# A Fourier mixer that transforms half of the positions of each block of 256 and fills the mirrored half by copies

## The chip, the cores and the metric

The kernel is one program that runs on all 8 cores of one Trainium2 chip, with no traffic between the cores. Cores 0 and 4 each compute one latent sample of 1024 positions; the other six cores share the 16 context prompts of 256 positions, up to four of them side by side as 1024 positions. All cores run the same instructions; what differs is in their inputs (tables, masks, weights of a mask). The time is the device time of the slowest core, in microseconds. The kernel before has a median of 1311.54 us over 3 runs (1310.16 to 1312.99).

## The reference, cut to what matters

The model has two layers. The change lies in the mixer of layer 1, which follows its first feed-forward block (`ffn(2)` in the kernel) and precedes its second (`ffn(3)`):

```python
def fourier_mix(h, w_out):
    bsz, t, _ = h.shape
    hg = h.astype(jnp.float32).reshape(bsz, t, FOURIER_GROUPS, D_MODEL // FOURIER_GROUPS)
    f = jnp.fft.fft2(hg, axes=(1, 3), norm='ortho').real
    return f.reshape(bsz, t, D_MODEL).astype(h.dtype) @ w_out

# in the trunk, for l == 1:
hh = modulate(rms_norm(x, g[1]), mod[:, 3], mod[:, 4])
y = fourier_mix(hh, prm['w_out_c'][l // 2])
x = x + mod[:, 5][:, None, :] * y
hh = modulate(rms_norm(x, g[2]), mod[:, 6], mod[:, 7])
```

There are 4 channel groups of 256 channels. For a sample the transform over positions has length 1024, for a prompt length 256. `mod` is a product of the conditioning vector with `w_ada[l]` (1024 by 9216); the kernel computes it in 18 slabs of 512 columns for each layer. The slabs (1,15), (1,12) and (1,13) give part of the scale and the shift that the norm after this mixer needs.

## The kernel before

Activations are kept with channels on the partitions: X (f32) and H (bf16, the normalised and modulated input) are 8 chunks of 128 channels by 1024 positions, worked on in two halves of 512 positions (`tk(0)`, `tk(1)`). Each engine has its program written out by hand, in order, and engines meet only at counting semaphores (`q.wait_ge(s_x, n)`). A wait that stands ahead of an instruction holds everything behind it on that engine.

PSUM is eight banks PS[0..7] of 512 f32 columns; PP[i] is the pair PS[2i], PS[2i+1]. Weights stream through RING, four slots of 1 MB, by DMAs that GpSimd issues in a fixed order, each when the former content of its slot has been given up (`given_up`): for an ada slab that is the matmul of the slab. WD holds the down-projection weights of a feed-forward block; in the mixer its memory holds the two position tables CT (cosine) and STt (sine), which SyncE loads once the down projection of `ffn(2)` has read its last weights (`s_dn` 48). HID's memory holds AB, the result of the channel transform.

Mixer 1 in TensorE's order (`mixer1`, L780):

- `channel(n)`, L746, n = 0 to 15: for 128 positions and two groups, four matmuls of 258 columns that give, for each group, 128 cosine and 128 sine channel frequencies and the one middle frequency. ScalarE or VectorE copies each into AB; the three PSUM pairs go round, so channel n waits for the copy of n - 3. The first eight need positions 0 to 511, the last eight positions 512 to 1023, whose H comes from VectorE's `normed` (8 multiplications) and ScalarE's `hmod` (8 activations).
- Between channel 7 and channel 8 stand the three slabs of ADA_FOU, `ada` (L389): 32 matmuls of one column each; the next one waits until VectorE has added the former to MOD.
- `middle(tb)`, L774: the middle frequency of the four groups for one half of the positions, 8 matmuls of 512 columns whose weights are 97 columns read with a step of 9 elements.
- `position(tb, g)`, L764: the transform over positions of one group and one half of the positions, 8 matmuls of 512 columns against CT into PS[2i] and 8 against STt into PS[2i+1]. ScalarE copies the sine part (ODD), VectorE then writes sum and difference into H, the channel pair of mirrored frequencies. ScalarE writes the middle frequencies as one row of H for each group.
- `out_proj(1)`, L493, with `out_block` (L471): 16 blocks (half t, chunk d) of 8 matmuls of 512 columns. Half 0 waits only for half 0 of the positions, half 1 for half 1. VectorE adds each block to X, ScalarE squares it, and TensorE sums the squares (`ss`) behind later blocks.

`ffn(3)` follows and keeps TensorE busy to the end.

## Time and profile before

| | us |
|---|---|
| median of 3 runs | 1311.54 |
| profiled execution, device time | 1314.1 |
| its span, core 0, the slowest | 1312.6 |
| shortest span of a core | 1298.3 |
| TensorE busy (share of the span) | 1201.5 (92%) |
| VectorE busy | 558.4 (43%) |
| ScalarE busy | 417.3 (32%) |

The device time is the span of the slowest core and 1.5 us around it. Busy shares are of one execution and of the slowest core. TensorE's clock has two levels here, 2.4 GHz (granted 1.00) and 1.2 GHz (granted 0.50); a stretch in between shows their mean. A matmul's own duration in the trace is longer than its pace: matmuls of 512 columns last 379 ns and follow each other every 216 ns at 2.4 GHz, so pieces are best read from start to start.

### The profile page before, as it was taken

The numbers are of one execution on the slowest core, as the hardware profiler recorded it, in microseconds if no ns is written. First come the engines' busy times: TensorE is split into PE (matmuls) and PEld (weight loads), VectorE is DVE, ScalarE is ACT, GpSimd is POOL, SyncE is SP. The second block draws the span as 40 slices with busy tenths as digits, with TensorE's granted clock in tenths as the row PEclk, the third lists the DMA queues.
The fourth block names the chain that finished last, engine by engine and source line by source line (L and its number), as shares of the span: only waits on it lengthen the run. The fifth ranks groups of instructions, "written<-read, shape, count | busy, mean of one in ns | idle before, by whom it ended". The sixth has DMA issues, their size and how long they took to land.

```text
span 1312.6 us, 17367 instructions; the slowest of 8 cores (1298.3 to 1312.6 us)
## 1 busy us (share of the span) xinstructions
PE 1201.5 (92%) x6301; PEld 561.8 (43%) x6414; DVE 558.4 (43%) x841; ACT 417.3 (32%) x597; POOL 118.7 (9%) x170
## 2 busy tenths in 40 slices
PE   1599999998797589999899999999996999999998
PEld 1244444443343244444344444444444444444444
DVE  1133321345985665355536434445644253422111
ACT  3351111237775865411111341111133254111100
POOL 1001000011352000001100001100000000010000
PEclk8799999999898889999999999999998999999999
DMA  9969966414424268579981059897316235893011
GB/s 182 201 108 161 172 113 109 85 13 96 109 49 80 66 117 155 93 137 153 170 153 30 0 101 157 157 172 141 68 25 170 56 70 95 156 145 64 17 56 57
DMA packets 27938, 139.75 MB, mean 106 GB/s; under 512 B 5072, under 2 KB 5328, under 8 KB 15952
## 3 DMA queue, kind: packets, MB, share of 16 engines
q0 software_dynamic: 22096, 121.12, 53.5%
q1 hardware_dynamic: 5760, 17.52, 4.0%
q8 instruction: 53, 0.87, 0.3%
q14 instruction: 29, 0.24, 0.1%
HBM read 251.33 MB, written 8.40 MB: 198 GB/s over the span
## 4 chain that ended last, share of the span: by engine, by line
PE 80%; DMA 9%; ACT 4%; DVE 3%; issue 3%; POOL 0%; DVEq 0%; ACTq 0%; SPq 0%; POOLq 0%
PE pp L386 44%; PE pp L460 23%; DMA RING<-wgu 5%; PE pp L489 4%; DMA RING<-wada 2%; PE pp L770 2%; DMA WD<-stab 2%; ACT SCR L832 2%; PE pp L650 1%; PE pp L627 1%; PE pp L559 1%; PE pp L633 1%; PE pp L538 1%; PE pp L513 1%; ACT L832 1%
## 5 line engine op out<-in xcount | busy, mean ns | idle before, releaser
L386 PE MATMUL pp<-H,RING 128*128 128x512 bf16 x2821 | 632.9, 383 | 20.2 <-DMA RING<-wgu 9.2
L386 PEld LDWEIGHTS pp<-H,RING 128*128 128x128 bf16 x2880 | 282.8, 99 | 361.9 <-issue 34.3
L832 ACT ACTIVATE SCR<-pp 128x512 f32<-128x512 f32 (+1 forms) x226 | 150.5, 668 | 525.9 <-PE pp L386 473.0
L460 PE MATMUL pp<-HID,WD 128*128 128x512 bf16 x1378 | 303.8, 379 | 1.7
L1075 DVE TENSOR_TENSOR HID<-SCR,pp 128x512 bf16<-128x512 f32 x176 | 121.0, 687 | 364.1 <-PE pp L386 363.8
L460 PEld LDWEIGHTS pp<-HID,WD 128*128 128x128 bf16 x1408 | 137.2, 98 | 164.2
L1078 DVE SCALAR_TENSOR_TENSOR X<-pp,COEF,X 128x512 f32<-128x512 f32 x96 | 71.9, 751 | 215.6 <-PE pp L460 191.5
L832 ACT ACTIVATE SCR<-X 128x512 bf16<-128x512 f32 (+1 forms) x96 | 58.8, 625 | 212.6 <-DVE X L1078 183.1
L1078 DVE SCALAR_TENSOR_TENSOR SCR<-RING,SCF,SCR 128x512 f32<-128x512 bf16 x133 | 99.6, 749 | 8.7 <-DVE SCR L1078 0.5
L832 ACT ACTIVATE H<-SCR,MOD,COEF 128x512 bf16<-128x512 f32 x96 | 71.4, 805 | 19.9 <-DVE MOD L1075 13.9
L1075 DVE TENSOR_TENSOR SCR<-X,SCR 128x512 f32<-128x512 f32 x96 | 62.2, 686 | 19.7 <-ACT SCR L832 18.1
L1536 POOL DMA_DIRECT2D RING<-wgu x44 | 23.5, 534 | 393.9 <-PE pp L386 254.9
L396 PE MATMUL pp<-SC,RING 128*128 128x1 bf16 x544 | 16.3, 164 | 39.5 <-DMA RING<-wada 31.6
L1536 POOL DMA_DIRECT2D RING<-wada x36 | 20.0, 557 | 313.9 <-PE pp L386 230.9
L627 PE MATMUL pp<-RING,SB 128*128 128x256 bf16 (+1 forms) x160 | 25.1, 290 | 23.5 <-DVE HID L1360 12.2
L1075 DVE TENSOR_TENSOR SCR<-SCR 128x512 f32<-128x512 f32 (+1 forms) x61 | 41.9, 686 | 4.9 <-ACT SCR L832 2.5
L489 PE MATMUL pp<-H,RING 128*128 128x512 bf16 x158 | 39.3, 379 | 0.2
L650 PE MATMUL pp<-SCR,HID 128*128 128x256 bf16 (+1 forms) x224 | 34.3, 283 | 0.3 <-DVE HID L1075 0.3
L1546 POOL DMA_DIRECT2D WD<-wdn x44 | 23.5, 539 | 118.6 <-PE pp L460 76.1
L396 PEld LDWEIGHTS pp<-SC,RING 128*128 128x128 bf16 x544 | 15.9, 98 | 42.5 <-issue 41.0
L832 ACT ACT_TABLE_LOAD x22 | 28.2, 1283 | 17.6 <-PE pp L386 5.6
L559 PE MATMUL pp<-H,RING 128*128 128x512 bf16 x124 | 31.4, 390 | 0.4
(108 smaller groups left out, 643.9 us busy)
## 6 DMA issues: line engine op xcount, KB each, us to landing
RING<-wgu POOLq DMA_DIRECT2D x44, 1024.0 KB, 13.7
RING<-wada POOLq DMA_DIRECT2D x36, 1024.0 KB, 10.3
WD<-wdn POOLq DMA_DIRECT2D x44, 512.0 KB, 15.7
RING<-win POOLq DMA_DIRECT2D x5, 1024.0 KB, 8.1
X<-xin SPq DMA_DIRECT2D x2, 2048.0 KB, 15.4
RING<-wout POOLq DMA_DIRECT2D x4, 1024.0 KB, 11.3
yout<-X SPq DMA_DIRECT2D x16, 256.0 KB, 2.0
RING<-btab POOLq DMA_DIRECT2D x4, 896.0 KB, 8.0
```

Source lines behind the costliest of these rows:

```text
L386: ins = e.matmul(out, wv[:, k, cols], H[:, k, tk(t)], start=k == 0, stop=k == 7)
L396: ins = e.matmul(PS[ADA_PS.get((l, s), 7)][:, cc:cc + 1], w[:, k, cc * 128:(cc + 1) * 128], SC[:, k:k + 1], start=k == 0, stop=k == 7)
L460: ins = e.matmul(PS[4 + g % 2], WD[:, f, d * 128:(d + 1) * 128], HID[:, f, tk(t)], start=f == 0, stop=f == NF - 1)
L489: ins = e.matmul(PS[OUT_PS[o]], w[:, k, (d % 4) * 128:(d % 4) * 128 + 128], mixed_rows(l, k, t), start=k == 0, stop=k == 7)
L559: ins = e.matmul(PS[QK_PP[u] * 2 + half], w[:, k, c0:c0 + 128], H[:, k, tk(t)], start=k == 0, stop=k == 7)
L627: e.matmul(S[:, h, a, cols], SB2[:, own, :], tb[:, h, var, e0 + cols.start:e0 + cols.stop], start=a == 0 and i == 0, stop=False)
L650: ins = e.matmul(PS[4 + ci % 2][:, h * 256 + cols.start:h * 256 + cols.stop], Vz[:, jt, j, h * 64:h * 64 + 128], EB[n % 3][:, h, a, cols], ...
L770: ins = e.matmul(PP[i % 2][:, tk(part)], AB[:, tt, g, part * 128:(part + 1) * 128], tab[:, tt, tk(tb)], start=tt == 0, stop=tt == 7)
L832: return e.activation(out=out, in_=in_, func=func, **kw)
L1075: return e.tensor_tensor(out=out, in0=in0, in1=in1, op=op)
L1078: return e.scalar_tensor_tensor(out=out, in0=in0, scalar=scalar, in1=in1, op0=op0, op1=op1)
L1536: e.dma_start(out=dst, in_=src).then_inc(s_ring[s], 16)
```

## The change

Three things change together.

1. **Half of the positions of each block.** The transform over positions is now computed for 516 columns instead of 1024: positions 0 to 127 of each block of 256 (512 columns), and position 128 of each block (4 columns, "quarter points"). The tables have 516 columns. `position(g)` runs once for a group, not twice. `quarter_points` computes the four extra columns for all groups, cosine and sine, in 64 matmuls of 4 columns; `middle` has 8 more of 4 columns.
2. **The mirrored half.** Positions 129 to 255 of each block are filled by symmetry: position k of one frequency equals the mirrored position of the mirrored frequency. For a prompt the mirror image lies in the same block; for a sample it lies in block 3 - b, read backwards. Both are covered by one formula with two mask columns `flip`, which are (1, 0) for a sample and (0, 1) for a prompt: ScalarE writes FLT = mask0 times the half row (`flipped`), VectorE writes mask1 times the half row plus FLT with its blocks in reverse order, at descending positions (`mirrored`). The middle frequency goes the same way through MID and MIDT, and is copied to H as one row of 1024 for each group (`middle_row`).
3. **Order.** The slab (1,12) goes behind channel 11 and (1,13) behind `position(0)`; `middle` waits for the cosine table and `quarter_points` for the sine table alone. Since a half t of the positions (two blocks) needs every position's mirror, the output projection no longer has a half that is ready early: `out_first` computes chunks 0 to 3 of half 0 in four PSUM banks, for groups 0 to 2 first (24 matmuls) and for group 3 last (8 matmuls).

```diff
-OUT_PS = [o % 4 if o < 8 else 4 + o % 2 for o in range(32)]
+OUT_PS = [o % 4 if o < 8 else 4 + o % 2 for o in range(16)] + [0, 1, 5, 7, 4, 0, 1, 5] + [4, 5] * 4
...
-    ctab_d = din("ctab", [128, 8, 1024], BF16)
-    stab_d = din("stab", [128, 8, 1024], BF16)
+    ctab_d = din("ctab", [128, 8, 516], BF16)
+    stab_d = din("stab", [128, 8, 516], BF16)
...
+        def out_first():
+
+            filled(("out", 1, 0))
+            q.wait_ge(s_fx, 2)
+            q.wait_ge(s_fcd, NFD + 6)
+            q.wait_ge(s_adad, ADA_N[ADA_FOU[-1]] + 1)
+            w = slab(("out", 1, 0))
+            for d in range(4):
+                for g in range(3):
+                    q.wait_ge(s_mir, 2 * g + 2)
+                    q.wait_ge(s_fmid, 4 + g)
+                    for k in (g, 4 + g):
+                        e.matmul(PS[OUT_PS[16 + d]], w[:, k, d * 128:d * 128 + 128], mixed_rows(1, k, 0), start=k == 0, stop=False)
+            q.wait_ge(s_mir, 8)
+            q.wait_ge(s_fmid, 7)
+            for d in range(4):
+                e.matmul(PS[OUT_PS[16 + d]], w[:, 3, d * 128:d * 128 + 128], mixed_rows(1, 3, 0), start=False, stop=False)
+                e.matmul(PS[OUT_PS[16 + d]], w[:, 7, d * 128:d * 128 + 128], mixed_rows(1, 7, 0), start=False, stop=True).then_inc(s_om, 1)
...
             q.wait_ge(s_rs, 2 * b1 + 1)
-            for ls in ADA_FOU:
-                ada(*ls)
-            for n in range(8, 16):
+            ada(*ADA_FOU[0])
+            for n in range(8, 12):
                 channel(n)
-            q.wait_ge(s_ft, 32)
+            ada(*ADA_FOU[1])
+            for n in range(12, 16):
+                channel(n)
             q.wait_ge(s_fcd, NFD)
             q.wait_ge(s_fca, NFA)
-            q.wait_ge(s_adad, ADA_N[ADA_FOU[-1]] + 1)
-            for tb in range(2):
-                middle(tb)
-                for g in range(4):
-                    position(tb, g)
+            q.wait_ge(s_ft[0], 16)
+            middle()
+            q.wait_ge(s_ft[1], 16)
+            quarter_points()
+            position(0)
+            ada(*ADA_FOU[2])
+            for g in range(1, 4):
+                position(g)
             out_proj(1)
...
+        def odd(g):
+            q.wait_ge(s_fm, 19 + g)
+            if g >= 2:
+                q.wait_ge(s_fcd, NFD + 2 * (g - 1))
+            act(ODD[g % 2], PP[g % 2][:, 512:1024], AF.Identity).then_inc(s_odd, 1)
+
+        def flipped(g):
+            for i in range(2):
+                q.wait_ge(s_fcd, NFD + 2 * g + i + 1)
+                if g >= 2:
+                    q.wait_ge(s_mir, 2 * (g - 2) + i + 1)
+                act(FLT[2 * (g % 2) + i][:, :, 1:128], blocks(H[:, g + 4 * i, :])[:, :, 1:128], AF.Identity,
+                    scale=par("flip")).then_inc(s_flt, 1)
+
+        def middle_row(g):
+            q.wait_ge(s_midm, 1)
+            q.wait_ge(s_fx, 2)
+            q.wait_ge(s_mir, 2 * g + 2)
+            act(H[32 * g:32 * g + 1, 4 + g, :], MID[32 * g:32 * g + 1, :], AF.Identity).then_inc(s_fmid, 1)
...
+            for g in range(4):
+                odd(g)
+                if g > 0:
+                    middle_row(g - 1)
+                flipped(g)
+            middle_row(3)
             out_proj(1)
...
+            for g in range(4):
+                q.wait_ge(s_odd, g + 2)
+                even, odd = PP[g % 2][:, 0:512], ODD[g % 2]
+                tt_(blocks(H[:, g, :])[:, :, 0:128], blocks(even), blocks(odd), ALU.add).then_inc(s_fcd, 1)
+                tt_(blocks(H[:, 4 + g, :])[:, :, 0:128], blocks(even), blocks(odd), ALU.subtract).then_inc(s_fcd, 1)
+                for i in range(2):
+                    q.wait_ge(s_fcd, NFD + 2 * g + i + 1)
+                    q.wait_ge(s_flt, 2 * g + i + 1)
+                    stt(mirrored(H[:, g + 4 * (1 - i), :]), blocks(H[:, g + 4 * i, :])[:, :, 1:128], par("flip", 1),
+                        FLT[2 * (g % 2) + i][:, ::-1, 1:128], ALU.mult, ALU.add).then_inc(s_mir, 1)
+                if g == 0:
+                    ada(*ADA_FOU[2])
             out_proj(1)
```

TensorE's order from channel 8 to the start of the output projection, in the kernel before (L396 is `ada`, L760 `channel`, L777 `middle`, L770 `position`, L489 `out_block`):

```order
L396 MATMUL pp<-SC,RING 128x1 x96
L760 MATMUL pp<-SCR,H 128x258 x32
L777 MATMUL pp<-WD,HID 97x512 x8
L770 MATMUL pp<-WD,HID 128x512 x64
L777 MATMUL pp<-WD,HID 97x512 x8
L770 MATMUL pp<-WD,HID 128x512 x64
L489 MATMUL pp<-H,RING 128x512 x24
```

The same place in the changed kernel (L409 is `ada`, L796 `channel`, L803 and L805 `middle`, L814 `quarter_points`, L824 `position`, L517 to L522 `out_first`):

```order
L409 MATMUL pp<-SC,RING 128x1 x32
L796 MATMUL pp<-SCR,H 128x258 x16
L409 MATMUL pp<-SC,RING 128x1 x32
L796 MATMUL pp<-SCR,H 128x258 x16
L803 MATMUL pp<-WD,HID 97x512 x8
L805 MATMUL pp<-WD,HID 97x4 x8
L814 MATMUL pp<-WD,HID 128x4 x64
L824 MATMUL pp<-WD,HID 128x512 x16
L409 MATMUL pp<-SC,RING 128x1 x32
L824 MATMUL pp<-WD,HID 128x512 x48
L517 MATMUL pp<-H,RING 128x512 x24
```

Two of the three slabs have moved down, 72 matmuls of 512 columns have gone, and 72 of 4 columns have come.

VectorE between channel 7 and the output projection, in the kernel before (HID is AB here, MOD takes a slab's result):

```order
L1075 TENSOR_TENSOR SCR<-X,SCR 128x512 x8
L1075 TENSOR_TENSOR MOD<-pp,PAR 128x4
L1078 SCALAR_TENSOR_TENSOR COEF<-MOD,PAR 128x8
L1075 TENSOR_TENSOR MOD<-pp,PAR 128x4 x2
L1500 CAST HID<-pp 128x2x258 x6
L1075 TENSOR_TENSOR H<-pp,SCR 128x512 x16
```

The same in the changed kernel (the first SCALAR_TENSOR_TENSOR into HID mirrors the middle frequencies, those into H mirror the groups):

```order
L1148 TENSOR_TENSOR MOD<-pp,PAR 128x4
L1151 SCALAR_TENSOR_TENSOR COEF<-MOD,PAR 128x8
L1588 CAST HID<-pp 128x2x258 x4
L1148 TENSOR_TENSOR MOD<-pp,PAR 128x4
L1588 CAST HID<-pp 128x2x258 x2
L1151 SCALAR_TENSOR_TENSOR HID<-HID,PAR 97x4x127
L1148 TENSOR_TENSOR H<-pp,HID 128x16 x2
L1148 TENSOR_TENSOR H<-pp,SCR 128x4x128 x2
L1151 SCALAR_TENSOR_TENSOR H<-H,PAR,HID 128x4x127 x2
L1148 TENSOR_TENSOR MOD<-pp,PAR 128x4
L1148 TENSOR_TENSOR H<-pp,SCR 128x4x128 x2
L1151 SCALAR_TENSOR_TENSOR H<-H,PAR,HID 128x4x127 x2
```

Each group keeps its sum and difference and has two mirroring instructions behind them; there are four groups now where there were eight half groups.

## Rows read from the trace of the kernel before

**Rows 1.** The page's chain that ended last, share of the span by engine

```profile
PE 80%; DMA 9%; ACT 4%; DVE 3%; issue 3%; POOL 0%; DVEq 0%; ACTq 0%; SPq 0%; POOLq 0%
```

**Rows 2.** Cores: span and mean granted TensorE clock

```profile
core 0: 1312.6 us, clock 0.967
core 1: 1300.2 us, clock 0.982
```

**Rows 3.** Timeline of TensorE, core 0, mixer 1: start us, length us, what, idle before

```profile
997.59 0.94 PE L396 MATMUL pp<-SC,RING 128*128 128x1 bf16 x32
1003.43 0.99 PE L396 MATMUL pp<-SC,RING 128*128 128x1 bf16 x32 [4.90 <-DVE MOD L1075]
1004.84 0.99 PE L396 MATMUL pp<-SC,RING 128*128 128x1 bf16 x32 [0.42 <-DVE MOD L1075]
1005.69 5.48 PE L760 MATMUL pp<-SCR,H 128*128 128x258 bf16 x32
1016.12 3.44 PE L777 MATMUL pp<-WD,HID 128*97 128x512 bf16 x8 [4.94 <-DMA WD<-stab]
...
1033.20 1.89 PE L777 MATMUL pp<-WD,HID 128*97 128x512 bf16 x8
1034.93 13.98 PE L770 MATMUL pp<-WD,HID 128*128 128x512 bf16 x63
1048.74 5.34 PE L489 MATMUL pp<-H,RING 128*128 128x512 bf16 x23
...
1079.53 1.67 PE L386 MATMUL pp<-H,RING 128*128 128x512 bf16 x7
```

**Rows 4.** DMA issues of 992 to 1012 us: count, KB each, median us to landing

```profile
WD<-ctab SPq DMA_DIRECT2D x1, 2048.0 KB, 9.9
WD<-stab SPq DMA_DIRECT2D x1, 2048.0 KB, 22.1
```

**Rows 5.** Timeline of SyncE's DMA issues, core 0

```profile
993.21 0.34 SPq L1660 DMA_DIRECT2D WD<-ctab  x1
```

**Rows 6.** Timeline of ScalarE, core 0, mixer 1

```profile
998.78 5.75 ACT L832 ACTIVATE H<-SCR,MOD,COEF 128x512 bf16<-128x512 f32 x8
...
1049.06 0.60 ACT L832 ACTIVATE SCR<-pp 128x512 f32<-128x512 f32 x1 [2.86 <-PE pp L770]
```

**Rows 7.** Timeline of VectorE, core 0, mixer 1

```profile
1003.40 0.17 DVE L1078 SCALAR_TENSOR_TENSOR COEF<-MOD,PAR 128x8 f32<-128x8 f32 x1
...
1011.28 0.70 DVE L1500 CAST HID<-pp 128x516 bf16<-128x516 f32 x1 [0.42 <-PE pp L760]
...
1049.76 1.29 DVE L1075 TENSOR_TENSOR H<-pp,SCR 128x512 bf16<-128x512 f32 x2 [2.17 <-ACT SCR L832]
```

**Rows 8.** Windows, core 0: PE, PEld, DVE, ACT, POOL busy, granted clock, DMA share, GB/s

```profile
1000.00:1002.00 2.00, 0.00 (x0) 0.00 (x0) 1.97 (x4) 2.00 (x4) 0.00 (x0) 1.00 1.01 295
1004.00:1006.00 2.00, 1.58 (x50) 1.46 (x48) 0.22 (x2) 0.54 (x1) 0.53 (x1) 0.50 0.97 213
1008.00:1010.00 2.00, 2.00 (x15) 1.40 (x12) 1.77 (x3) 0.29 (x1) 0.00 (x0) 0.77 0.98 221
```

**Rows 9.** TensorE's weight loads of `middle` with the engine otherwise idle, core 0

```profile
1017.07 0.27 PEld L777 LDWEIGHTS pp<-WD,HID 128*97 128x97 bf16 x1 [0.15 <-issue]
```

**Rows 10.** Groups of instructions by form: count, busy us, mean ns, idle before

```profile
L1078 DVE SCALAR_TENSOR_TENSOR SCR<-RING,SCF,SCR 128x512 f32<-128x512 bf16 x133 | 99.6, 749 | 8.7 <-DVE SCR L1078 0.5
...
L1078 DVE SCALAR_TENSOR_TENSOR WD<-HID,PAR,WD 128x1020 f32<-128x1020 f32 x2 | 3.2, 1612 | 0.1
...
L832 ACT ACTIVATE SCR<-X 128x512 f32<-128x512 f32 x48 | 30.2, 630 | 180.5 <-DVE X L1078 160.4 <-DVE SCR L1075 20.1
...
L832 ACT ACTIVATE SCR<-SCR 128x1024 f32<-128x1024 f32 x8 | 8.5, 1056 | 0.7
...
L832 ACT ACTIVATE HID<-HID,SM 128x1024 f32<-128x1024 f32 x4 | 4.3, 1134 | 0.0
```

**Rows 11.** Core 1, timeline of TensorE at the start of `middle`

```profile
1005.11 2.03 PE L777 MATMUL pp<-WD,HID 128*97 128x512 bf16 x8 [1.16 <-DVE HID L1500]
```

More of the change, by code:

```diff
@@ L273, in build @@
     ODD = SG
-    CT, STt = view(wdr, 0, [8, 1024], BF16), view(wdr, 16, [8, 1024], BF16)
+    MID, MIDT = view(hid, 20, [T], BF16), view(hid, 22, [4, 128], BF16)
+    FLT = [view(hid, 24 + i, [4, 128], BF16) for i in range(4)]
+    ODDX = view(hid, 28, [16], F32)
+    CT, STt = view(wdr, 0, [8, 516], BF16), view(wdr, 9, [8, 516], BF16)
     CS1 = view(scr, 22, [4, 2, 258], BF16)
@@ L484, in out_block @@
                     q.wait_ge(s_ox, d - 3)
+            elif l == 1 and t == 0:
+                if d >= 5:
+                    q.wait_ge(s_ox, o - 3)
             else:
@@ L762, in channel, with middle, quarter_points, position @@
             ins.then_inc(s_fm, 1)
[L764 to L767 removed]
+        def middle():
+            for tt in range(8):
+                e.matmul(PS[6][0:97, :], ABM[:, tt, 256:256 + 96 * 9 + 1:9], CT[:, tt, 0:512], start=tt == 0, stop=tt == 7)
+            for tt in range(8):
+                ins = e.matmul(PS[5][0:97, 0:4], ABM[:, tt, 256:256 + 96 * 9 + 1:9], CT[:, tt, 512:516], start=tt == 0, stop=tt == 7)
+            ins.then_inc(s_fm, 1)
+        def quarter_points():
+            for part, tab in enumerate((CT, STt)):
+                for g in range(4):
+                    c0 = part * 16 + g * 4
+                    for tt in range(8):
+                        ins = e.matmul(PS[4][:, c0:c0 + 4], AB[:, tt, g, part * 128:(part + 1) * 128], tab[:, tt, 512:516],
+                                       start=tt == 0, stop=tt == 7)
+            ins.then_inc(s_fm, 1)
+        def position(g):
+            if g >= 2:
+                q.wait_ge(s_fcd, NFD + 2 * (g - 1))
             for part, tab in enumerate((CT, STt)):
                 for tt in range(8):
[L770 removed]
+                    ins = e.matmul(PP[g % 2][:, tk(part)], AB[:, tt, g, part * 128:(part + 1) * 128], tab[:, tt, 0:512],
                                    start=tt == 0, stop=tt == 7)
[L772 to L777 removed]
             ins.then_inc(s_fm, 1)
@@ L1045, in mixer1 @@
             channel(14)
-            for tb in range(2):
-                for g in range(4):
-                    position(tb, g)
-                middle(tb)
+            middle()
+            q.wait_ge(s_fm, 18)
+            act(ODDX, PS[4][:, 16:32], AF.Identity).then_inc(s_odd, 1)
+            for g in range(4):
[4 more added lines that the diff above has]
+            middle_row(3)
             out_proj(1)
@@ L1658, in sp_program @@
         q.wait_ge(s_dn, 48)
-        for out, d in ((CT, ctab_d), (STt, stab_d)):
-            e.dma_start(out=out, in_=d).then_inc(s_ft, 16)
+        e.dma_start(out=CT, in_=ctab_d).then_inc(s_ft[0], 16)
+        e.dma_start(out=STt, in_=stab_d).then_inc(s_ft[1], 16)
         for t in range(2):
@@ L1706, in _consts @@
     t = np.arange(1024, dtype=np.float64)
+    order = np.concatenate([np.arange(128) + 256 * i for i in range(4)] + [128 + 256 * np.arange(4)])
     b = 2 * np.pi * (np.outer(t, t) % 1024) / 1024.0
```

80 lines of the change are left out of this document (42 added, 38 removed).

## The prediction, made before the changed kernel ran

> **What bounds the kernel now.** I read the chain that ended last first. It lies on TensorE for 80% of the span and on DMA for 9% [rows 1], so what is taken from TensorE's own work counts in full, unless another engine becomes late. Next the cores: core 0 sets the time, 12.4 us behind core 1 [rows 2]. Both run the same instructions, so I work on core 0. Then TensorE's timeline through mixer 1 [rows 3]. The reader is to see three stretches there. First, from the end of slab (1,15) to the start of `middle`, TensorE mostly waits: 4.90 us for the next slab, whose predecessor VectorE adds only after its 8 normalisations, then 32 channel matmuls in 5.5 us, then 4.94 us for the sine table. Second, from 1016.12 to 1048.74, it is dense: 32.6 us of `middle` and `position`. Third, from 1048.74 to 1079.53, 30.8 us of output projection, dense too.
>
> The two tables are 2 MB each, issued at 993.2 us [rows 5]; the cosine table lands 9.9 us after its issue and the sine table 22.1 us after [rows 4], while DMA is full (share 0.97 to 1.01) in the windows read [rows 8].
>
> **The stretch up to `middle`.** Slab (1,12) now stands behind channel 11. Channels 8 to 11 need the first four chunks of `hmod`. ScalarE makes 8 in 5.75 us from 998.78 [rows 6], 0.72 each, so channel 8 may start at 998.78 + 4 x 0.72 = 1001.7, where before channels began at 1005.69 [rows 3]. The clock falls during this idle stretch: it is 1.00 in 1000 to 1002 with TensorE idle since 998.5, 0.50 in 1004 to 1006, and full again only within 1008 to 1010 [rows 8]. At 1.2 GHz four matmuls of 258 columns take 4 x 0.215 = 0.86 us (twice 258 columns over 2.4 GHz, an estimate that the pace of 0.43 us for 512 columns, 3.44/8 in the first `middle` [rows 3], bears out).
>
> Channels 8, 9, 10 run at 1001.7 to 1004.3. Channel 11 waits for the copy of 8; VectorE comes to it behind the slab's addition, after 1003.6 [rows 7], and has it at 1004.3. So 11 ends at 1005.2, the slab takes 1.0 us (0.99 [rows 3]), and channels 12 to 15 take 4 x 0.86 = 3.4 us: to 1009.6 with the slab's handover included (1005.2 + 1.0 + 3.4), about a microsecond less if the clock comes back by 1007. VectorE's last copy takes 0.70 [rows 7]. `middle` can start at 1009.3 to 1010.4; I take 1010.0.
>
> The tables must be there by then. Both together are now 2.1 MB, as much as the cosine table alone, which landed at 993.2 + 9.9 = 1003.1 against the same neighbours. So they should both be in around 1003 to 1005, at least 4 us early, and the wait of 4.94 us goes without a successor but the copy of channel 15. Core 1 shows this other limit already: its `middle` waited 1.16 us, for the copy and not for a table [rows 11]. Gain of the stretch: 1016.12 - 1010.0 = 6.1 us (5.7 to 6.8).
>
> **`middle` and `position`.** At 2.4 GHz a group of 16 matmuls takes (1048.74 - 1034.93)/4 = 3.45 us, and `middle` 1.73 us (1034.93 - 1033.20) [rows 3]. New sum:
>
> - `middle`, 8 matmuls of 512 columns: 1.7.
> - its 8 matmuls of 4 columns. Their weights are the strided 97 columns, whose load lasts 0.27 us [rows 9] and is not hidden behind 4 columns. Between the pace of ada's matmuls below and 0.27 each this is 0.2 to 2.2 us; I take 0.15 each, 1.2.
> - `quarter_points`, 64 matmuls of 4 columns. The nearest row is a slab: 32 matmuls of one column in 0.94 us [rows 3], 0.029 each, so 1.9. As an upper end, one at 0.1 us each would be 6.4.
> - four groups: 4 x 3.45 = 13.8.
> - slab (1,13) between groups 0 and 1: 0.85 (1005.69 - 1004.84).
>
> That is 19.4 us against 32.6: a gain of 13.2 us, of which 13.8 from half the positions, 1.7 from one `middle` and 1.7 from the first `middle` no longer running at 1.2 GHz, less 4.0 for what is added.
>
> A rule of the Trainium skill speaks on the strided load: "TensorE: Matmul & The Clock Gate", section "Weight-path perf modes", says that the fast weight load is taken only with 128 weight columns, and its section on LDWEIGHTS gives columns over 1.2 GHz, by which 97 columns would be an estimated 0.08 us, and the 8 small matmuls 0.65 us where I take 1.2. Rows 9 agree that these loads are slow (0.27 us).
>
> **The wait at the output projection.** This is what the change adds. Before, half 0 was ready when half 1 was being transformed, so TensorE went through at 1048.74 without a gap [rows 3]. Now all of H hangs on group 3. Counting from TensorE's start of `out_first`: ScalarE's copy of the sine part starts 0.32 later (1049.06 against 1048.74) and ends at 0.92 [rows 3, 6]. Behind it stands `middle_row(2)`, 1024 elements of one partition, 1.06 by the nearest row (1.13 at most) [rows 10]; it ends at 1.9. TensorE has done its first four matmuls (groups 0 and 1) at 0.86 and needs that row for group 2: a stall of 1.0 us. Then 20 matmuls, 4.3 us, to 6.2. Meanwhile VectorE writes sum and difference by 2.3 (1.29 for both [rows 7]), ScalarE the two flips (0.63 each by [rows 10], 0.7 with a mask) by 3.2, VectorE the two mirrors (0.75 each [rows 10]) by 4.0, ScalarE `middle_row(3)` by 5.1. The last 8 matmuls want it at 6.2: covered with 1.1 us to spare. Within a group VectorE works 1.3 + 1.5 = 2.8 and ScalarE 0.6 + 1.06 + 1.4 = 3.1 us, both under the 3.45 of TensorE, ScalarE by little. The bounds of a mirror are 0.75 and, from the slowest row of its kind, 1612/1020 x 508 = 0.8 us [rows 10]; backwards reading is in no row.
>
> The rest of the projection has the same number of matmuls and sums of squares: 30.8 us. GpSimd's load for slab (1,13)'s slot leaves some 10 us later, but its data is needed only in `ffn(3)`, 40 us on; nothing queued behind it on GpSimd is wanted before `position` ends.
>
> **Sum.** 6.1 + 13.2 - 1.0 = 18.3 us off core 0. Against the profiled execution's own 1314.1 us this gives 1295.8; that execution lies 2.6 above the median of the runs shown, and from the median it is 1311.5 - 18.3 = 1293.2 us. Core 1 loses no table wait and gains about 14, so core 0 stays slowest.
>
> **The rivals.**
>
> *ScalarE's chain is late.* The cover above is 0.35 us in a group and 1.1 us at the end. If flips take the 0.8 us of the activations with scale and bias that feed H (5.75/8 = 0.72 apart [rows 6]) and one row of 1024 takes 1.13, with a handover of 0.1 at each of four meetings, a group takes 3.6 to 4.0 instead of 3.45, and the end slips by up to 2 more. For: five dependent steps between two engines. Against: every step has a row. Price 2 to 4 us: 1296.
>
> *The small matmuls cost more, or the clock falls over them.* After channel 15 come 80 matmuls of which 72 have 4 columns, and before them an idle stretch that sends the clock to half. If it is at half through `middle` and group 0, add 1.7 and 16 x 0.216 = 3.5; if a small matmul takes 0.1 us, add 4.5. Price 4 to 7 us: 1299. For: after both idle stretches the clock was at half on core 0 [rows 8], and the first `middle` ran its 8 matmuls in 3.44 us [rows 3]. Against: the slab at 997.59 came between dense stretches and the clock was still 1.00 at 1000. The Trainium skill, "TensorE: Matmul & The Clock Gate", section "What's actually happening", says that the slow clock is the default and activity releases it; by this rule thin work is a danger here.
>
> *The tables are still late.* If the transfer goes by its 128 rows and not by its bytes, the sine table lands at 1015.3 again and `quarter_points`, due at 1010.0 + 1.7 + 1.2 = 1012.9, waits 2.4 us for it, perhaps with 1.7 more for a clock at half behind it: 1297. Against: at 213 to 295 GB/s with DMA full [rows 8] bytes are what fills it.
>
> *Slower than before: the mirrors bind.* If a mirroring instruction took x us, four groups on VectorE would end 0.7 + 4 x (1.3 + 2x) after group 0, then 1.1 for the row, instead of the 17.4 us (0.85 + 3 x 3.45 + 6.2) from there to the last 8 matmuls. To eat the whole gain this must be 35.7, so x = 3.6 us. That is the point from which the change loses; with x = 4 the time is 1315. It would need backwards access at 7 ns an element where rows give 1.6 ns at most [rows 10].
>
> That the change saves nothing because another core or DMA sets the end is not open: mixer 1 lies on TensorE's own chain in every stretch.
>
> **How the numbers follow.** Forecast 0.69; ScalarE late 0.12; small matmuls or clock 0.11; tables 0.04; mirrors bind 0.02; the last 0.02, for no change or a loss from a cause outside these, is split evenly. The forecast's own range, from the ends above (6.8 instead of 6.1, 1.0 for the strided ones, no stall; or 5.7, 1 more, a stall of 2), is 1290.5 to 1296. Upwards the first two rivals reach 1299, so I give 1290 to 1299. A measurement of this kernel tells a change of about 0.2% from none, 2.6 us; all cases but the last two are far below 1308.9. Faster 0.96, same 0.01, slower 0.03.
>
> **What would show it.** In the changed profile of core 0, against its own start of channel 0: the wait in front of channel 8 ends on ScalarE's H; `middle` starts some 17 us after channel 0 (23.1 before) and waits on VectorE's copy, not on a DMA; its first 8 matmuls are 0.216 apart; the small ones take 3 us together; `position` groups are 3.45 apart; TensorE has one gap of 1 us in `out_first`, ended by ScalarE, and none ahead of the last 8. A gap there, a DMA as the releaser, or a clock of 0.50 after `middle` began would show the rivals. If the groups are more than 3.5 apart and VectorE is busy throughout, the prices of the mirrors are wrong.

## The result, and the profile after

The changed kernel takes 1292.33 us, the median of 4 runs (1291.17 to 1293.78), against 1311.13 us of the kernel before in the same measurement (1310.16 to 1312.99). The ratio is 0.9855, with a 95% interval of 0.9838 to 0.9873: 18.8 us, or 1.45%. The forecast was 1293.2 us. In some executions of the later measurements a die ran at a lower granted clock; these are left out of every median and ratio here.

The page of the profile shows nearly the same shares as before [rows 1]; TensorE's busy time has gone down from 1201.5 to 1183.7 us, and DMA moves 2.1 MB less:

```profile
span 1289.6 us, 17394 instructions; the slowest of 8 cores (1283.6 to 1289.6 us)
...
PE 1183.7 (92%) x6302; PEld 555.0 (43%) x6414; DVE 559.7 (43%) x844; ACT 421.5 (33%) x601; POOL 118.4 (9%) x170
...
PE 80%; DMA 9%; ACT 4%; DVE 3%; issue 3%; POOL 0%; DVEq 0%; ACTq 0%; POOLq 0%
```

TensorE's timeline of core 0, which answers to [rows 3], from channel 0 to `ffn(3)` (L796 is `channel`, L409 `ada`, L803 and L805 `middle`, L814 `quarter_points`, L824 `position`, L517 to L522 `out_first`, L399 `ffn`). Columns are the start in us, the length, what ran, and in brackets the idle time before it and what ended that:

```profile
988.68 2.23 PE L796 MATMUL pp<-SCR,H 128*128 128x258 bf16 x16
...
993.29 0.94 PE L409 MATMUL pp<-SC,RING 128*128 128x1 bf16 x32
997.56 3.50 PE L796 MATMUL pp<-SCR,H 128*128 128x258 bf16 x16 [3.33 <-ACT H L884]
1000.90 0.94 PE L409 MATMUL pp<-SC,RING 128*128 128x1 bf16 x32
1001.70 2.06 PE L796 MATMUL pp<-SCR,H 128*128 128x258 bf16 x16
1004.93 2.03 PE L803 MATMUL pp<-WD,HID 128*97 128x512 bf16 x8 [1.16 <-DVE HID L1588]
1006.79 1.38 PE L805 MATMUL pp<-WD,HID 128*97 128x4 bf16 x8
1008.03 1.75 PE L814 MATMUL pp<-WD,HID 128*128 128x4 bf16 x64
1009.86 3.40 PE L824 MATMUL pp<-WD,HID 128*128 128x512 bf16 x15
1013.09 0.94 PE L409 MATMUL pp<-SC,RING 128*128 128x1 bf16 x32
1013.89 10.52 PE L824 MATMUL pp<-WD,HID 128*128 128x512 bf16 x47
1024.25 1.03 PE L517 MATMUL pp<-H,RING 128*128 128x512 bf16 x4
1026.54 4.26 PE L517 MATMUL pp<-H,RING 128*128 128x512 bf16 x19 [1.27 <-ACT H L884]
1030.64 0.38 PE L521 MATMUL pp<-H,RING 128*128 128x512 bf16 x1
...
1056.26 0.38 PE L429 MATMUL pp<-SCR,ONESB 128*128 128x512 bf16 x1 [0.20 <-ACT SCR L884]
1056.63 1.67 PE L399 MATMUL pp<-H,RING 128*128 128x512 bf16 x7
```

What the reader is to see: the wait for a table is gone, the 32 channel matmuls are split by a slab, and the waits left are for ScalarE's H (3.33 us), VectorE's copy (1.16 us) and, new, ScalarE's `middle_row(2)` inside `out_first` (1.27 us). From channel 0 to `ffn(3)` it is 1056.63 - 988.68 = 67.95 us, against 1079.53 - 992.97 = 86.56 us before, with 992.97 the start of channel 0 in the kernel before. I call this length the stage. It is the number to compare kernels by, for this reason: in every profile and on every core, what follows the stage took 233 us (232.9 to 233.4), and channel 0 began anywhere from 981 to 994 us, depending on the core and the execution; the kernels shown here are the same up to that point. Core 0's span fell by 23.0 us between the two profiles, but 4.3 of these lie ahead of channel 0, where nothing was changed. The stage accounts for 18.6.

The two tables, which answer to [rows 4], land 5.2 and 7.6 us after their issue, not 9.9 and 22.1:

```profile
WD<-ctab SPq DMA_DIRECT2D x1, 1032.0 KB, 5.2
WD<-stab SPq DMA_DIRECT2D x1, 1032.0 KB, 7.6
```

### The profile page after: what moved, and what is told of

The parts are those of the page before. It is cut to its first block, busy times and chain, and to the rows that moved or that the text cites. A ratio compares the mean times of both kernels' runs of the same rounds, so it can differ in the third digit from the quotient of the medians.

```text
span 1289.6 us, 17394 instructions; the slowest of 8 cores (1283.6 to 1289.6 us)
## 1 busy us (share of the span) xinstructions
PE 1183.7 (92%) x6302; PEld 555.0 (43%) x6414; DVE 559.7 (43%) x844; ACT 421.5 (33%) x601; POOL 118.4 (9%) x170
## 4 chain that ended last, share of the span: by engine, by line
PE 80%; DMA 9%; ACT 4%; DVE 3%; issue 3%; POOL 0%; DVEq 0%; ACTq 0%; POOLq 0%
PE pp L399 43%; PE pp L473 23%; DMA RING<-wgu 6%; PE pp L501 3%; DMA RING<-wada 2%; ACT SCR L884 2%; PE pp L686 1%; PE pp L663 1%; PE pp L824 1%; PE pp L595 1%; PE pp L574 1%; PE pp L669 1%; PE pp L549 1%; ACT H L884 1%; ACT L884 1%
## 5 line engine op out<-in xcount | busy, mean ns | idle before, releaser
L399 PE MATMUL pp<-H,RING 128*128 128x512 bf16 x2820 | 629.8, 382 | 20.4 <-DMA RING<-wgu 10.3
L399 PEld LDWEIGHTS pp<-H,RING 128*128 128x128 bf16 x2880 | 281.8, 98 | 359.9 <-issue 31.0
L1148 DVE TENSOR_TENSOR SCR<-X,SCR 128x512 f32<-128x512 f32 x96 | 62.5, 687 | 19.4 <-ACT SCR L884 17.8
L409 PE MATMUL pp<-SC,RING 128*128 128x1 bf16 x544 | 16.2, 164 | 34.8 <-DMA RING<-wada 32.2
L663 PE MATMUL pp<-RING,SB 128*128 128x256 bf16 (+1 forms) x160 | 25.2, 292 | 22.1 <-DVE HID L1434 12.2
L409 PEld LDWEIGHTS pp<-SC,RING 128*128 128x128 bf16 x544 | 16.1, 98 | 38.0 <-issue 36.2
L501 PE MATMUL pp<-H,RING 128*128 128x512 bf16 x126 | 31.9, 379 | 0.1
L595 PE MATMUL pp<-H,RING 128*128 128x512 bf16 x124 | 31.0, 386 | 0.5 <-ACT WD L884 0.2
```

The source lines that it names most:

```text
L399: ins = e.matmul(out, wv[:, k, cols], H[:, k, tk(t)], start=k == 0, stop=k == 7)
L409: ins = e.matmul(PS[ADA_PS.get((l, s), 7)][:, cc:cc + 1], w[:, k, cc * 128:(cc + 1) * 128], SC[:, k:k + 1], start=k == 0, stop=k == 7)
L501: ins = e.matmul(PS[OUT_PS[o]], w[:, k, (d % 4) * 128:(d % 4) * 128 + 128], mixed_rows(l, k, t), start=k == 0, stop=k == 7)
L595: ins = e.matmul(PS[QK_PP[u] * 2 + half], w[:, k, c0:c0 + 128], H[:, k, tk(t)], start=k == 0, stop=k == 7)
L663: e.matmul(S[:, h, a, cols], SB2[:, own, :], tb[:, h, var, e0 + cols.start:e0 + cols.stop], start=a == 0 and i == 0, stop=False)
L1148: return e.tensor_tensor(out=out, in0=in0, in1=in1, op=op)
```

## What the stage is on all 8 cores

Stage lengths by core, each from the timeline of that core (us). The third column is where `middle` starts, counted from channel 0.

| kernel | stage, cores 0 to 7 | start of `middle` |
|---|---|---|
| before | 86.56 81.32 81.35 86.71 86.20 81.54 81.47 86.27 | 19.3 to 19.5, or 22.7 to 23.2 |
| after | 67.95 67.92 71.17 67.94 69.46 68.14 71.11 68.00 | 16.1 to 17.8 |
| after, second profile | 69.32 67.89 71.18 67.93 67.96 67.96 67.84 71.19 | 16.0 to 17.8 |
| after, third profile | 71.15 67.97 67.75 71.23 67.94 69.34 69.32 67.94 | 16.0 to 17.8 |

Two things stand in this table that one core's timeline doesn't show. Before, four cores of eight waited 4.7 to 5.0 us for the sine table and four didn't wait at all. After, most cores take 67.9 us, but 3 or 4 of 8 take 69.3 to 71.2.

The first: in each of the pairs (0,1), (2,3), (4,5), (6,7) it is the core whose channel 0 comes later that waits. Core 1, the early one of its pair, had its sine table 16.4 us after issue, where core 0 had it after 22.1. The same order of landing times held in every pair of the three kernels here that load full tables, 12 of 12 (the late core 20.9 to 22.5 us, the early one 15.3 to 18.6). The Trainium skill says in "HBM Reference", section "Specifications (TRN2)", that the two cores of a domain share their memory bandwidth. The 12 pairs fit that, but that sharing is the cause is not shown: no run here switched one core of a pair off. The late cores are also those that set the time. That is why a gain of 5 us on half of the cores counted in full.

The second is TensorE's clock. Core 2 of the changed kernel in windows of 2 us (busy time of PE, PEld, DVE, ACT, POOL, then the granted clock, the DMA share and GB/s):

```profile
core 2: us, PE busy (x) PEld busy (x) DVE busy (x) ACT busy (x) POOL busy (x), PEclk, DMA share, GB/s
...
998.00:1000.00 2.00, 2.00 (x27) 1.48 (x24) 0.59 (x2) 0.57 (x1) 0.53 (x1) 0.50 0.83 172
...
1004.00:1006.00 2.00, 2.00 (x13) 2.00 (x13) 0.00 (x0) 0.00 (x0) 0.00 (x0) 1.00 0.99 205
1006.00:1008.00 2.00, 2.00 (x68) 1.88 (x69) 0.10 (x1) 1.39 (x4) 0.00 (x0) 1.00 0.57 119
1008.00:1010.00 2.00, 2.00 (x8) 0.76 (x7) 0.86 (x3) 0.18 (x1) 0.00 (x0) 0.64 0.00 0
1010.00:1012.00 2.00, 2.00 (x6) 0.72 (x5) 0.00 (x0) 0.00 (x0) 0.00 (x0) 0.51 0.03 8
```

The clock has come back to 1.00 for `middle`, then the 72 small matmuls run, from 1004.9 to 1007.8 (the 13 of the first of these two windows hold the last of `middle`'s 512 columns too; TensorE counts as fully busy). Within the window from 1008, when group 0 is already dense work, it falls to 1.2 GHz again. So core 2 loses time at two places: 1.6 us because the first fall lasts longer (its `middle` starts at 17.8 instead of 16.25) and 1.7 us by the second fall. In three profiles of the changed kernel the second fall is there on 10 of 24 cores. The two falls are not independent: on 6 of the 24 cores the first lasts some 6.8 us instead of 3.4, and all 6 have the second; of the other 18 it is on 4.

## Experiments

The experiments were measured in three later jobs, in which the kernel before took 1313.7, 1314.9 and 1312.6 us. The changed kernel ran again in the second and the third, with 1295.5 and 1293.6. So medians are compared by their ratio to the kernel before, and stages directly. Where a variant differs from the changed kernel by less than 5 us, the intervals of their ratios overlap: there it is the stages that show the difference.

**The order of the slabs alone** (on the kernel before, with its full tables and full transform):

```diff
-            for ls in ADA_FOU:
-                ada(*ls)
-            for n in range(8, 16):
+            ada(*ADA_FOU[0])
+            for n in range(8, 12):
                 channel(n)
+            ada(*ADA_FOU[1])
+            for n in range(12, 16):
+                channel(n)
...
+                    position(tb, 0)
+                    ada(*ADA_FOU[2])
```

> The kernel before with one part of the change alone: slab (1,12) behind channel 11 and slab (1,13) behind the first position group; full transform, full tables. Theory (TensorE's own work and the table wait share the gain): on the slowest core the sine table, 22.1 us after its issue, still sets the start of `middle`, so the channels finish earlier only to wait longer. Two loads of 1 MB into RING leave later, so the table may land 0 to 3 us sooner; 0.85 us of slab (1,13) comes onto the dense stretch. Median 1308 to 1312 us. Rival (the order of the slabs is a gain of its own): `middle` starts 4 to 6 us earlier, median 1305 to 1307 us.

The edit also moves VectorE's additions of these slabs to the same places. Measured: 1314.73 us, ratio 1.0008 (0.9997 to 1.0020): nothing gained. TensorE on core 0 got its channels done 3.3 us earlier and waited longer, 8.08 us instead of 4.94. The clock was then at half for `middle` and the first 2 us of group 0 (16 matmuls in 4.2 us):

```profile
1003.89 2.06 PE L760 MATMUL pp<-SCR,H 128*128 128x258 bf16 x16
1014.03 3.71 PE L777 MATMUL pp<-WD,HID 128*97 128x512 bf16 x8 [8.08 <-DMA WD<-stab]
```

The table landed 21.9 us after issue against 22.1: the later RING loads did not help it. The order is no gain of its own; the wait takes all of it on the late cores. Their stages are 86.9 to 88.6 us against 86.2 to 86.7 in the kernel before, for the slab that has come onto the dense stretch and the clock; the early cores gain 0.4 to 1.5 us, which the time of the slowest core doesn't show. The small forecast gain did not come either.

**The slabs together, in the changed kernel:**

```diff
-            ada(*ADA_FOU[0])
-            for n in range(8, 12):
-                channel(n)
-            ada(*ADA_FOU[1])
-            for n in range(12, 16):
+            for ls in ADA_FOU:
+                ada(*ls)
+            for n in range(8, 16):
                 channel(n)
...
             position(0)
-            ada(*ADA_FOU[2])
```

> The changed kernel with its three slabs together ahead of channel 8, as before the change. Theory: from the end of slab (1,15) to channel 8 it takes 7.2 us as before the change instead of 3.3, the channels then run to `middle` in 6.4 us instead of 7.4, and the dense stretch is 0.85 us shorter: plus 2 us, median about 1294.5 us (1293.5 to 1296). Rival (the order carries the whole 6.1 us of the first stretch): plus 5 to 6 us, 1297 to 1298 us.

Measured: 1296.53 us, ratio 0.9873 (0.9856 to 0.9891); stages of 70.3 us on five cores and 72.9 on three. Against 67.95 that is 2.4 us, where 2 had been expected. `middle` starts 19.4 us after channel 0 on the five and still waits for the copy, not for a table. The clock is at half for some 7 us around the channels on these five and for 10 on the three, where it is 3.4 on most cores of the changed kernel:

```profile
994.94 0.99 PE L409 MATMUL pp<-SC,RING 128*128 128x1 bf16 x32 [4.90 <-DVE MOD L1145]
...
1003.91 2.03 PE L803 MATMUL pp<-WD,HID 128*97 128x512 bf16 x8 [1.16 <-DVE HID L1581]
```

So the order is worth 2.4 us once the tables are small, and nothing to the slowest core before.

**Full-size tables, in the changed kernel** (the same work; zeros behind the columns in use):

```diff
-    ctab_d = din("ctab", [128, 8, 516], BF16)
-    stab_d = din("stab", [128, 8, 516], BF16)
+    ctab_d = din("ctab", [128, 8, 1024], BF16)
+    stab_d = din("stab", [128, 8, 1024], BF16)
```

> The changed kernel, but both tables are transferred at their former size of 2 MB each, with zeros behind the 516 columns that are used; the work on all engines is the same. Theory: table bytes are what made the wait of 4.94 us, but with two RING loads now leaving later the sine table should land 17 to 20 us after its issue, against 19.1 us at which `quarter_points` wants it: plus 0 to 3 us, median 1292 to 1295 us. Rival (the smaller tables carry the gain of the first stretch): TensorE waits 5 us or more for a table, 1297 us or more. Second rival (transfer time goes by rows, not bytes): the landing is the same 5.2 and 7.6 us after issue as in the changed kernel.

Measured: 1300.77 us, ratio 0.9903 (0.9887 to 0.9918). The cost is that of the first rival, not the theory's 0 to 3 us, though the wait alone is shorter than the 5 us it named. Four cores, again the late ones of the pairs, take 73.5 to 73.9 us for the stage and the other four 67.7 to 68.0, as in the changed kernel. The late cores waited 3.0 to 4.0 us for the sine table, and then had their clock at half for most of group 0; core 0:

```profile
1012.74 1.83 PE L814 MATMUL pp<-WD,HID 128*128 128x4 bf16 x64 [3.04 <-DMA WD<-stab]
1014.81 3.62 PE L824 MATMUL pp<-WD,HID 128*128 128x512 bf16 x8 [0.24 <-issue]
```

The DMA issues of the same kernel, KB each and the median us from issue to landing:

```profile
WD<-stab SPq DMA_DIRECT2D x1, 2048.0 KB, 21.8
```

Eight matmuls of 512 columns in some 3.4 us are 0.43 apart, the pace of 1.2 GHz. The table's bytes are worth 5.5 to 6.0 us on the late cores: the wait itself and 2 to 3 for what the clock does behind it. That the landing goes by rows is excluded: twice the bytes in the same 128 rows took 21.8 instead of 7.6 us.

**Every mirroring instruction twice:**

```diff
+                    q.wait_ge(s_mx, 2 * g + i - 1)
+                    stt(MIR2[i], blocks(H[:, g + 4 * i, :])[:, :, 1:128], par("flip", 1),
+                        FLT[2 * (g % 2) + i][:, ::-1, 1:128], ALU.mult, ALU.add).then_inc(s_mx, 1)
                     stt(mirrored(H[:, g + 4 * (1 - i), :]), blocks(H[:, g + 4 * i, :])[:, :, 1:128], par("flip", 1),
```

> The changed kernel with every mirroring instruction of VectorE done twice, the first time into a buffer that nothing reads: 8 more instructions of some 0.72 us. Theory (the chain through ScalarE and VectorE is covered by TensorE's 3.45 us a group, with about 1 us to spare at the end): a group takes VectorE 1.3 + 4 x 0.72 = 4.2 us and some 0.4 of handovers, so it becomes the bound: the last row is ready at 0.9 + 4 x 4.6 + 1.1 = 20.4 us after group 0, against 17.6 us now: plus 2 to 4 us, median 1294 to 1296 us, with TensorE waiting ahead of the last 8 matmuls of `out_first`. Rival (mirrors are far off the path): within 0.5 us of the changed kernel, 1292 us. Rival (they already bind): plus 5.8 us, 1298 us.

Measured: stages of 71.7 to 71.8 us on five cores, 3.8 more than in the changed kernel, and 73.2 and 75.3 on the others; 1299.78 us, ratio 0.9897 (0.9880 to 0.9915). The median lies above the expected one by more than the stage explains; in its profile two cores reached channel 0 at 993 us, which may be a part of that. VectorE's groups are 4.6 to 4.8 us apart, the 4.6 of the forecast (VectorE's timeline on core 1, with the lines between left out; each line is the sum and the difference of one group):

```profile
1016.93 1.28 DVE L1150 TENSOR_TENSOR H<-pp,SCR 128x512 bf16<-128x512 f32 x2
...
1021.52 1.28 DVE L1150 TENSOR_TENSOR H<-pp,SCR 128x512 bf16<-128x512 f32 x2
...
1026.31 1.28 DVE L1150 TENSOR_TENSOR H<-pp,SCR 128x512 bf16<-128x512 f32 x2
```

TensorE's wait in `out_first` grew to 3.3 to 3.8 us on all cores; it came ahead of group 2's first matmul, not ahead of the last 8 as I had expected. So in the changed kernel the mirrors are covered, and with twice as many the chain through ScalarE and VectorE, at 4.6 us and more a group, is the bound in place of TensorE's 3.45. Where between the two it starts to bind was not measured.

**The slabs in the gap:** all three ahead of channel 8, but (1,12) and (1,13) with PSUM columns of their own, so they run while TensorE waits for H.

```diff
-ADA_PS = {(0, 11): 4, (0, 14): 5}
+ADA_PS = {(0, 11): 4, (0, 14): 5, (1, 12): 6, (1, 13): 6}
+ADA_C0 = {(1, 13): 4}
...
-            q.wait_ge(s_adad, n)
+            if (l, s) not in ADA_FOU[1:]:
+                q.wait_ge(s_adad, n)
```

> The changed kernel with all three slabs ahead of channel 8 again, but with their own PSUM columns, so that (1,12) and (1,13) run in the 3.3 us in which TensorE waits for H, without waiting for VectorE; VectorE adds them to MOD behind the copy of channel 11. Theory: 0.9 us of slab (1,12) leaves the channels' stretch and 0.8 us of slab (1,13) the dense one, and nothing else moves, since the two RING loads that now leave earlier meet tables that land 8 us before they are wanted: minus 1.7 us from channel 0 to `ffn(3)`, 66.3 us, median 1290.6 us. Rival (VectorE's copies bound the channels): only 0.8 us is gained. Rival (earlier RING loads push the tables out): no gain or a loss, with TensorE waiting for a table. If TensorE's clock falls because the engine is idle, a gap of 1.4 us instead of 3.3 may also leave the clock at full, which would be another 1 to 2 us.

Measured: stages of 66.25 to 66.6 us on seven cores and 68.1 on one; 1293.53 us, ratio 0.9838 (0.9824 to 0.9852). The stage is 1.5 us shorter, against 1.7 expected. The wait for H is 1.73 us instead of 3.33 (TensorE's timeline, core 0, channels 8 to 15):

```profile
993.03 5.53 PE L799 MATMUL pp<-SCR,H 128*128 128x258 bf16 x32 [1.73 <-ACT H L884]
```

Yet the clock fell all the same (0.50 for about 3 us around channel 8 on every core). A second fall came on one core of 8. The median of the changed kernel in the same job is 1295.46 us, ratio 0.9863 (0.9843 to 0.9882).

> The changed kernel again, to be compared on the same chip with the three that follow: median 1292.3 us, and from the start of channel 0 to the start of `ffn(3)` 67.95 us on every core.

As expected in the stage on 5 cores, with a clock of 0.50 in group 0 on the three others; on those the stage is 69.3 to 71.2, so the 67.95 on every core did not come. The median lay 3.1 us above the first measurement's, as the kernel before did by 3.7.

**`out_first` by groups:** 16 matmuls of groups 0 and 1, then group 2, then group 3.

```diff
-            for d in range(4):
-                for g in range(3):
+            for g, d in [(g, d) for gs in ((0, 1), (2,)) for d in range(4) for g in gs]:
```

> The changed kernel with `out_first` in another order: groups 0 and 1 for all four chunks first (16 matmuls, 3.45 us), then group 2 (8), then group 3 (8). Theory: the stall of 1.27 us behind the first four matmuls is a wait for `middle_row(2)`, which is ready 2.2 us after the start; with 16 matmuls ahead of it the wait goes, and what is next is `middle_row(3)`, ready at 5.4 us against 5.2: minus 1.0 to 1.1 us, 66.9 us from channel 0 to `ffn(3)`, median 1291.2 us. Rival: the group 3 chain is the bound and the stall only moves behind the 24 matmuls: no gain.

Measured: 67.0 us on six cores and 70.2 to 70.3 on two, 0.93 less than the changed kernel in either case; 1293.83 us, ratio 0.9842 (0.9829 to 0.9855), where 1291.2 had been expected. The 1.27 us wait is gone, and 0.3 us is left between the 24 matmuls and the last 8 (TensorE's timeline, core 0): 1021.18 + 24 x 0.216 = 1026.36, against 1026.66:

```profile
1021.18 5.34 PE L516 MATMUL pp<-H,RING 128*128 128x512 bf16 x23
1026.66 0.38 PE L520 MATMUL pp<-H,RING 128*128 128x512 bf16 x1
```

**Both:** the edits of the two kernels above in one kernel, run twice, the second time beside the changed kernel again.

> Both of the two above. Theory: they lie in different places and add up: minus 2.7 us, 65.2 us from channel 0 to `ffn(3)`, median 1289.6 us. Rival (they share a resource): the sum is less than the parts.

> The kernel of b3 again, to settle on one chip whether it is ahead of the changed kernel: from channel 0 to `ffn(3)` 65.4 to 65.8 us on every core, median 2 to 4 us under the changed kernel in the same job, since it also has fewer cores whose clock falls a second time. What could hide it: channel 0 starts at 982 to 994 us by core and execution, whatever the kernel.

> The changed kernel beside b3 on the same chip: 67.9 us from channel 0 to `ffn(3)` on 5 of 8 cores and 69.3 to 71.2 on the others, and a median of about 1292 to 1295 us.

Measured: stages of 65.3 to 65.8 us on 16 cores of 16 in two profiles, 2.2 to 2.6 under the usual 67.9 of the changed kernel, and no second fall of the clock on any. The medians were 1293.95 us (ratio 0.9836, 0.9823 to 0.9849) beside 1295.46, and then 1289.97 us (0.9829, 0.9814 to 0.9843) beside 1293.59 (0.9857, 0.9837 to 0.9877). Twice it is ahead of the changed kernel, by 1.5 and 3.6 us in the medians and by 0.0027 and 0.0028 in the ratios, and the ratios' intervals still overlap a little. That the stage is shorter is shown; how much of it the slowest core keeps is not settled. The changed kernel's third profile has four cores at 67.8 to 68.0 us and four at 69.3 to 71.2, one more than expected.

**Fillers:** `b3` with 11 dense matmuls more, 3 between the slabs, 4 in the wait for H, 4 in the wait for the last copy.

```diff
             ada(*ADA_FOU[1])
+            fill(3)
             ada(*ADA_FOU[2])
+            fill(4)
...
+            fill(4, 7)
```

> The kernel of b3 (slabs in the gap, `out_first` by groups) with 11 matmuls of 504 columns more whose result nothing reads: 3 between slabs (1,12) and (1,13), 4 behind (1,13), where TensorE waits 1.7 us for H, and 4 behind channel 15, where it waits 1.16 us for the last copy. In every trace so far the granted clock falls to 0.50 within 1 to 2 us around channel 8. Theory (the engine's idle and thin time before it makes the clock fall): with 1.5 us of dense work among the slabs and no wait ahead of `middle`, the fall comes later or not at all on most cores; channels 8 to 15 then take 1 to 2 us less and channel 0 to `ffn(3)` comes to 64 to 65 us against 65.6 in b3. Rival (the fillers cost as much as they save, or the clock falls all the same for the slabs' one-column matmuls): 65.6 us or more, clock at 0.50 at the same place. Fillers can't lengthen the waits much: 7 take 1.5 us.

Measured: stages of 65.3 to 65.4 us on four cores and 66.8 to 66.9 on the other four; 1290.77 us, ratio 0.9836 (0.9821 to 0.9852), beside 1289.97 of `b3`. Neither case came as it was stated: the clock did not fall at the old place on most cores, and yet nothing is gained. On 7 cores the clock did stay at 1.00 through the channels, and `middle` did not start earlier for it (15.4 us after channel 0, as in the best cores of `b3`): TensorE then waits 0.98 us for VectorE's copy of channel 8. And on 4 of these 7 the clock fell later, during the last of the small matmuls. TensorE's timeline on core 0, channels 11 to 15:

```profile
999.87 2.86 PE L798 MATMUL pp<-SCR,H 128*128 128x258 bf16 x20 [0.98 <-DVE HID L1595]
```

The windows of the same core, from the small matmuls into group 0, with the columns of core 2's windows above:

```profile
1006.00:1008.00 2.00, 2.00 (x48) 2.00 (x48) 0.00 (x0) 0.76 (x3) 0.00 (x0) 1.00 1.00 184
1008.00:1010.00 2.00, 2.00 (x34) 1.17 (x31) 0.97 (x3) 0.82 (x2) 0.00 (x0) 0.58 0.98 205
```

**Without the thin stretch:** 63 of the 72 matmuls of 4 columns left out.

```diff
-                    for tt in range(8):
+                    for tt in range(7, 8):
```

> The changed kernel with 63 of its 72 matmuls of 4 columns left out (seven of eight in each sum), so positions 128, 384, 640 and 896 and a few middle values are wrong; all else is as in the changed kernel. On 3 of 8 cores in each of two traces of the changed kernel the clock falls a second time, within the small matmuls or the first position group, and these cores take 1.4 to 3.2 us more from channel 0 to `ffn(3)`. Theory (the thin stretch of 3 us makes it fall): without it all 8 cores keep 1.00 from `middle` on and take 67.95 - 2.7 = 65.2 us, except where the first fall lasts longer. Rival (the fall comes from the waits of 3.33 and 1.16 us before, not from the thin matmuls): 2 to 4 cores still show 0.50 in the first position group and 67 to 68 us.

Measured: after `middle` began, the clock stayed at 1.00 on 8 of 8 cores, where the changed kernel has the second fall on 10 of 24. The stages are 65.2 to 65.3 us on three cores and 66.9 to 67.0 on five; the five are those whose first fall lasted longer, which this edit doesn't touch. The median is 1291.13 us, ratio 0.9840 (0.9818 to 0.9861). From the start of `middle` to the output projection every core took 16.7 us, against 19.3 without a second fall and 21.0 with one. Core 2, one of the five, with the columns of core 2's windows above; the nine small matmuls that are left end at 1003.0 and group 0 begins:

```profile
1002.00:1004.00 2.00, 1.92 (x18) 1.33 (x18) 0.00 (x0) 1.20 (x3) 0.00 (x0) 1.00 0.99 201
1004.00:1006.00 2.00, 2.00 (x11) 0.89 (x10) 0.97 (x3) 0.27 (x2) 0.00 (x0) 1.00 0.50 102
```

By itself 0 of 8 would be thin evidence, since `b3`, which keeps its small matmuls, had 0 of 16. The five cores with the longer first fall make it stronger. In the kernels that have the changed kernel's order up to this place (its three profiles, `out_first` by groups, and the mirrors twice) 10 of 40 cores had a longer first fall, and all 10 had the second as well; here 5 had the longer first fall and none the second. So in this order the second fall needs the thin stretch; `b3` shows that the stretch alone does not bring it. The stretch costs its own 2.6 us and, on some cores, 1.7 more.

## Why the prediction was right, point by point

**The bound.** TensorE's chain, as read: the stage is shorter by 18.6 us on core 0 where 18.3 were forecast, and the median by 18.8. That the sum is this close is in part luck: two terms were off by 0.8 us and 0.6 us and cancelled (below), and the second fall of the clock, which the forecast had not counted in, lengthens the stage by 1.4 to 3.3 us on 10 of 24 cores, though not on core 0 of the first profile.

**The stretch up to `middle`: right in total, with one size off.** Channel 8 was released by H with 3.33 us of wait, and `middle` by VectorE's copy with 1.16 us, as forecast. It started 16.25 us after channel 0 instead of 17.0, a gain of 6.9 instead of 6.1. The term that was mis-sized is the clock: I took 1.2 GHz nearly to channel 15, and it came back 3.3 us after channel 8 began (at about 1000.8). The order has to do with it: with the three slabs ahead of channel 8, each waiting for VectorE, the clock stayed at half for 7 to 10 us on all 8 cores, with them apart for 3.4 on 18 of 24. Three slabs ahead of channel 8 that don't hold it up left it at 3.3 to 3.5 on 8 of 8, so it is not their one-column matmuls alone; that it is the later start of channel 8 fits, and is not tested by itself. On the other 6 cores it came back some 3.4 us later in spite of the order, and `middle` started at 17.7 to 17.8, so the bounds I gave, 16.3 to 17.4, were too narrow on both sides. The tables landed 8.2 us after channel 0 began; I had expected 10 to 12. The reason that I gave for dropping the table wait was sound in bytes, and the profile of core 0 alone could not say what it was worth with the new order: 5.5 to 6.0 us, through the late cores of the pairs.

**`middle` and `position`: right.** 19.32 us on core 0, forecast 19.4. The 8 small matmuls with strided weights took 1.24 us (1.2 forecast), the 64 others 1.83 (1.9), and the groups keep their 3.45. By the rule for weight columns in the Trainium skill, "TensorE: Matmul & The Clock Gate", section "LDWEIGHTS (loading the stationary operand)", the eight loads alone would be an estimated 0.65; the measured 1.24 us holds loads and matmuls together.

**The wait at the output projection: right in place, 0.6 us too small.** The output projection takes 32.4 us against 30.8 before: 1.6 instead of 1.0. TensorE resumed 2.29 us after the start of `out_first`, where I had 1.9 for the end of the row; ScalarE's part was as forecast, and the handover took 0.36 us, which I had left out:

```profile
1024.51 0.60 ACT L884 ACTIVATE SCR<-pp 128x512 f32<-128x512 f32 x1 [0.42 <-PE pp L824]
1025.13 1.05 ACT L884 ACTIVATE H<-HID 1x1024 bf16<-1x1024 bf16 x1
1026.21 1.33 ACT L884 ACTIVATE HID<-H,PAR 128x508 bf16<-128x508 bf16 x2
1028.53 1.05 ACT L884 ACTIVATE H<-HID 1x1024 bf16<-1x1024 bf16 x1 [0.99 <-DVE H L1151]
```

The rest, 0.2 us, is a wait for the last square before `ffn(3)`. The last 8 matmuls began 6.39 us after the start, and `middle_row(3)` ended at 5.33: the cover of 1.1 us was there.

**The rivals.** *ScalarE late*: no. *The small matmuls cost more, or the clock falls over them*: its first half is wrong, its second half is true on 10 of 24 cores, at 1.4 to 3.3 us with the longer first fall included. I had it as one case for the whole kernel, priced at 4 to 7 us; it is a matter of each core. One of the signs that I had named for it, a clock of 0.50 after `middle` began, is there on these cores and not on core 0 of the first profile, which was the one I had named. *Tables still late*: no. *Mirrors bind*: no; a mirror lasts 0.74 to 0.75 us, backwards or not. But the formula behind the 3.6 us was too kind. With 1.5 us in place of a mirror's 0.75 it gives 0.7 + 4 x (1.3 + 3.0) + 1.1 = 19.0 against 17.4, a loss of 1.6 us, and the run with every mirror twice lost 3.8. The formula has no handovers; on core 1 of that run VectorE waited 0.7 to 0.9 us in each of groups 1 to 3 for ScalarE's first flip. Going on from there by the formula's 8 us for each us of x, all of the 18.6 us would be eaten at an estimated 1.5 + (18.6 - 3.8)/8 = 3.35 us a mirror; no run tested that point. The sentence that core 0 stays slowest held in the first two profiles and not in the third: with the table wait gone the spans of the cores lie within 6.0 to 7.2 us, and another core may be last.

## What to carry to other kernels

Read the same stretch on all cores before pricing a wait: here half of the cores had it, they were the late ones of each pair, and they were also those that set the time. An order that lets work start earlier is worth nothing until the transfer behind it lands earlier too; the order gained the slowest core nothing before the tables shrank and 2.4 us after. Where a change puts many thin matmuls between dense ones, look at the granted clock behind them on every core, and put thin work into a wait that exists anyway.
